# Key chunks moved ahead of value chunks, and both halves of a triangular substitution on one engine

**Profile.** One profiled execution on the slowest core, in us unless ns is written; L12 is line 12 of the kernel. 1 busy time (PEld: TensorE's weight loads), 2 busy tenths in 40 slices (PEclk: granted clock), 3 DMA queues, 4 the chain that ended last, 5 costly groups with the idle time before them and its releaser, 6 DMA issues.

```text
span 556.9 us, 9523 instructions; the slowest of 8 cores (544.9 to 556.9 us)
## 1 busy us (share of the span) xinstructions
PE 486.2 (87%) x4002; PEld 364.6 (65%) x4002; DVE 329.9 (59%) x502; ACT 287.0 (52%) x399; POOL 134.4 (24%) x132
## 2 busy tenths in 40 slices
PE   0659999999999589549948899999997999999995
PEld 0437787877777554237845588888885457777773
DVE  3898767767676038986311433344345568888852
ACT  3735663858585178323411555455533548676731
POOL 0872023131211107970010332333370000000000
PEclk9879999999999899959966899999999999999999
DMA  8910111112321975003986022265207999999601
GB/s 204 293 36 4 38 39 38 39 38 65 70 75 52 232 261 94 0 0 98 139 229 256 2 76 78 78 235 221 78 3 229 302 350 321 335 334 351 268 1 39
DMA packets 39565, 77.98 MB, mean 140 GB/s; under 512 B 30593, under 2 KB 30593, under 8 KB 35169
## 3 DMA queue, kind: packets, MB, share of 16 engines
q1 hardware_dynamic: 36354, 76.97, 44.5%
q10 hardware_dynamic: 3168, 0.39, 0.5%
HBM read 72.77 MB, written 3.67 MB: 137 GB/s over the span
## 4 chain that ended last, share of the span: by engine, by line
PE 72%; DVE 12%; DMA 7%; issue 3%; ACT 3%; ACTq 1%; SPq 0%; POOL 0%; DVEq 0%
PE bank L1331 18%; PE bank L1841 8%; PE bank L1819 5%; PE bank L1686 4%; DMA l_spill<-lst 3%; PE bank L1623 3%; PE bank L1824 3%; PE bank L1787 3%; DVE xs L424 3%; DVE xprod L422 2%; DVE u_lo L963 2%; PE bank L1521 2%; PE bank L1502 2%; DMA xT<-in_xT 2%; PE bank L1373 2%
## 5 line engine op out<-in xcount | busy, mean ns | idle before, releaser
L1331 PE MATMUL bank<-u_hi,w_hi 128*128 128x512 f32 x160 | 66.3, 414 | 20.8 <-DVE u_lo L963 20.8
L1258 DVE TENSOR_TENSOR ff_lo<-ff,ff_hi 128x1024 fp32r<-128x1024 f32 x56 | 64.9, 1221 | 13.8 <-ACT ff_hi L890 13.8
L890 ACT ACTIVATE ff_hi<-ff 128x1024 fp32r<-128x1024 f32 x56 | 54.8, 1050 | 22.0 <-PE bank L1841 16.2
L1331 PE MATMUL bank<-u_lo,w_hi 128*128 128x512 f32 x160 | 65.1, 407 | 0.0
L1331 PE MATMUL bank<-u_hi,w_lo 128*128 128x512 f32 x160 | 65.0, 406 | 0.0
L586 POOL TENSOR_TENSOR wgate_lo<-wgate,wgate_hi 128x512 fp32r<-128x512 f32 x24 | 34.2, 1454 | 95.2 <-ACT wgate_hi L816 95.2
L1331 PEld LDWEIGHTS bank<-u_hi,w_hi 128*128 128x128 f32 x160 | 31.2, 195 | 32.0 <-issue 13.5
L1331 PEld LDWEIGHTS bank<-u_lo,w_hi 128*128 128x128 f32 x160 | 31.2, 195 | 7.5
L1331 PEld LDWEIGHTS bank<-u_hi,w_lo 128*128 128x128 f32 x160 | 31.3, 195 | 6.9
L563 POOL CAST w_hi<-w_raw 128x1024 fp32r<-128x1024 f32 x8 | 9.4, 1180 | 86.5 <-DMA w_raw<-in_w_z 86.5
L1819 PE MATMUL bank<-ff_hi,hT_hi 128*128 128x512 f32 x64 | 25.9, 405 | 0.5 <-ACT hT_hi L916 0.5
(11 more groups left out here) (329 smaller groups left out, 1161.2 us busy)
## 6 DMA issues: line engine op xcount, KB each, us to landing
ff<-in_w_ff_up SPq DMA_DIRECT2D x8, 2048.0 KB, 11.8
ff<-in_w_ff_down SPq DMA_DIRECT2D x8, 2048.0 KB, 12.0
wgate<-in_w_gate SPq DMA_DIRECT2D x8, 1024.0 KB, 5.9
w_raw<-in_w_z SPq DMA_DIRECT2D x10, 512.0 KB, 3.7
own_slot<-in_w_own SPq DMA_DIRECT2D x5, 1024.0 KB, 7.9
xT<-in_xT SPq DMA_DIRECT2D x8, 512.0 KB, 12.3
wout<-in_w_out SPq DMA_DIRECT2D x2, 2048.0 KB, 15.0
wo_mla<-in_w_o_mla SPq DMA_DIRECT2D x1, 2048.0 KB, 13.8
```

Of the source, the lines that this page charges most:

```text
L890: nc.scalar.activation(ff_hi[n % FF_HIS][:, piece], ff[n % FF_SLOTS][:, piece], ACT.Copy).then_inc(s_wh, 1)
L1258: nc.vector.tensor_tensor(ff_lo[n % FF_SLOTS][:, piece], ff[n % FF_SLOTS][:, piece], ff_hi[n % FF_HIS][:, piece].bitcast(F32), ALU.subtrac ...
L1331: ins = mm(ps[2 * b + g], st[b][:, k, :], mv[:, k, t], start=(k == 0 and m == 0), stop=(k == KD - 1 and m == 2))
```

**Starting point.**

| what | value |
|---|---|
| time, median of 3 runs | 563.97 us (560.93 to 566.0) |
| the profiled execution: its own time, and its span | 558.83 us, 556.9 us |
| cores, spans | 544.9 to 556.9 us |
| TensorE busy | 486.2 us (87%) |
| VectorE busy | 329.9 us (59%) |
| ScalarE busy | 287.0 us (52%) |
| GpSimd busy | 134.4 us (24%) |
| DMA | 77.98 MB, mean 140 GB/s |

**Task.**

```python
u = rms_norm(h, norm_mix); proj = u @ w_in
z_rwkv, c_q, c_kv, k_rope, gate_a, gate_b = _split(proj, IN_SIZES)
zr, zk, zv, zw, za, zg = _split(token_shift(z_rwkv, mu_shift), RWKV_SIZES)
def step(state, inp):                       # RWKV-7, over all tokens
    r_t, w_t, k_t, v_t, a_t, b_t = inp
    sa = jnp.einsum('bhvk,bhk->bhv', state, a_t)
    state = (state * w_t[:, :, None, :] + sa[..., None] * b_t[:, :, None, :]
             + v_t[..., None] * k_t[:, :, None, :])
    return state, jnp.einsum('bhvk,bhk->bhv', state, r_t)
# latent attention: softmax(causal(q @ k^T)) @ v, with q from c_q, and k, v from c_kv
h = h + (sigmoid(gate_a) * y_a + sigmoid(gate_b) * y_b) @ w_out
h = h + jnp.square(jax.nn.relu(rms_norm(h, norm_ffn) @ w_ff_up)) @ w_ff_down
```

**Patch.** The projection takes its chunks in another order: keys 0, values 0, keys 1, values 1, keys 2, keys 3, values 2, values 3, latent. The sums and the L products are placed anew among them, in part midway through a chunk, and the last L products stand ahead of the latent's projection. Their store is issued by the sync queue, and `lp` is loaded right behind it, ahead of own-token weights 2 to 4 and the up-projection weights. VectorE substitutes both halves in one 4-D operation; 5 rows stand before the own tokens' third r chunk, 2 more before `cT`, 10 more before the rotation of q, 7 more before the scores, and the last 7 behind head 0. GpSimd keeps only memsets there. The two halves are stored together.

```diff
-ROWS_BEFORE_Q = 11
-ROWS_BEFORE_SCORES = 22
-ROWS_OF_HEAD = 4
-HEADS_WITH_ROWS = -((ROWS_BEFORE_SCORES - BL + 1) // ROWS_OF_HEAD)
+ROWS_BEFORE_R, ROWS_BEFORE_C, ROWS_BEFORE_Q, ROWS_BEFORE_SCORES = 5, 7, 17, 24
...
+K_AT, V_AT = (1, 3, 5, 6), (2, 4, 7, 8)
+
+
 def k_chunk(c):
-    return 1 + 2 * c
+    return K_AT[c]
 
 
 def v_chunk(c):
-    return 2 + 2 * c
+    return V_AT[c]
 
...
-        slots = [place(x, f"own_slot{n}", [P, 8 * KB]) for n, x in enumerate((190.125, 22, 30, 198.125, 62))]
+        slots = [place(x, f"own_slot{n}", [P, 8 * KB]) for n, x in enumerate((190.125, 176.0625, 22, 198.125, 62))]
...
-        def identity(ops, chain, eng, b):
-
-            chain(eng, ops.memset(xs[b][:], 0.0))
-            chain(eng, ops.memset(xs[b][:].rearrange("p s t -> p (s t)")[:, 0:BL * BL:BL + 1], 1.0))
-
-        def substitute(eng, ops, chain, b, rows):
-
-            eng.wait_ge(s_lp, 16)
+        def identity():
+
+            dch(nc.vector, nc.vector.memset(xs[:], 0.0))
+            dch(nc.vector, nc.vector.memset(xs[:].rearrange("p b s t -> p b (s t)")[:, :, 0:BL * BL:BL + 1], 1.0))
+
+        def substitute(rows):
+
             for r in rows:
                 cols, later_rows = r + 1, BL - 1 - r
-                shape = [P, cols, later_rows]
-                prod = xprod[:, b, 0:cols * later_rows].rearrange("p (s t) -> p s t", t=later_rows)
-                later = xs[b][:, 0:cols, r + 1:BL]
-                chain(eng, ops.tensor_tensor(prod, lp[:, b, r, r + 1:BL].unsqueeze(1).to_broadcast(shape),
-                                             xs[b][:, 0:cols, r:r + 1].to_broadcast(shape), ALU.mult))
-                chain(eng, ops.tensor_tensor(later, later, prod, ALU.add))
+                shape = [P, 2, cols, later_rows]
+                prod = xprod[:, 0:2 * cols * later_rows].rearrange("p (b s t) -> p b s t", b=2, t=later_rows)
+                later = xs[:, :, 0:cols, r + 1:BL]
+                dch(nc.vector, nc.vector.tensor_tensor(prod, lp[:, :, r, r + 1:BL].unsqueeze(2).to_broadcast(shape),
+                                                       xs[:, :, 0:cols, r:r + 1].to_broadcast(shape), ALU.mult))
+                dch(nc.vector, nc.vector.tensor_tensor(later, later, prod, ALU.add))
 
...
-                    if w >= 8:
-                        store_l(sp, sp, w - 8)
+                    if w >= 7:
+                        store_l(sp, sp, w - 7)
...
                 sp.wait_ge(s_pj, NZ - 1)
                 load_own(0)
+                sp.wait_ge(s_ek, RC)
+                load_own(1)
+                store_l(sp, sp, 3)
+                for b in range(2):
+                    sp.wait_ge(s_ls[b], 16 * 12)
+                sp.dma_start(lp[:].rearrange("p b s t -> p (b s t)"),
+                             l_dram[:].rearrange("c e i m b s t -> (c e i m) (b s t)")).then_inc(s_lp, 16)
                 sp.wait_ge(s_pj, NZ)
-                load_own(1)
-                store_l(sp, sp, 2)
                 for n in range(2, OWN_LOADS):
                     load_own(n)
                 sp.dma_start(w_uk[:], a["w_uk"]).then_inc(s_u, 16)
                 sp.dma_start(w_uq[:], a["w_uq"]).then_inc(s_u, 16)
                 sp.dma_start(w_uv[:], a["w_uv"]).then_inc(s_u, 16)
-                for b in range(2):
-                    sp.wait_ge(s_ls[b], 16 * 12)
-                sp.dma_start(lp[:].rearrange("p b s t -> p (b s t)"),
-                             l_dram[:].rearrange("c e i m b s t -> (c e i m) (b s t)")).then_inc(s_lp, 16)
...
+                for b in range(2):
+                    sp.dma_start(x_dram[:, :, b].rearrange("n m s t -> (n m) (s t)"), xs[:, b].rearrange("p s t -> p (s t)")).then_inc(s_xst, 16)
+                sp.dma_start(x11_dram[:].rearrange("n m t s -> (n m) (t s)"), zt[:].rearrange("p t s -> p (t s)")).then_inc(s_xst, 16)
+                sp.wait_ge(s_xst, 48)
                 sp.wait_ge(s_xz, 1)
                 for m in range(2):
                     sp.dma_start(xall[CH * m:CH * m + BL, :, BL:CH], l21_dram[m].rearrange("s c n t -> s (c n) t")).then_inc(s_xl, 16)
-                sp.wait_ge(s_xd[0], 1)
-                sp.dma_start(x_dram[:, :, 0].rearrange("n m s t -> (n m) (s t)"), xs[0][:].rearrange("p s t -> p (s t)")).then_inc(s_xst[0], 16)
-                sp.dma_start(x11_dram[:].rearrange("n m t s -> (n m) (t s)"), zt[:].rearrange("p t s -> p (t s)")).then_inc(s_xst[0], 16)
-                sp.wait_ge(s_xst[0], 32)
-                load_blocks(0)
-                sp.wait_ge(s_xd[1], 1)
-                sp.dma_start(x_dram[:, :, 1].rearrange("n m s t -> (n m) (s t)"), xs[1][:].rearrange("p s t -> p (s t)")).then_inc(s_xst[1], 16)
+                for b in range(2):
+                    load_blocks(b)
                 for m in range(2):
                     sp.dma_start(x11g[CH * m:CH * m + BL, :, :], x11_dram[:, m].rearrange("n t s -> t n s")).then_inc(s_xl, 16)
-                sp.wait_ge(s_xst[1], 16)
...
-                pool.wait_ge(s_ek, RC)
-                nc.gpsimd.memset(xall[:, :, 0:BL], 0.0).then_inc(s_xz, 1)
-                pool.wait_ge(s_xz, 1)
                 pool.wait_ge(s_op, 1)
                 nc.gpsimd.memset(qT[QH:QH + 1, :, :], 1.0).then_inc(s_q1, 1)
-                pool.wait_ge(s_q1, 1)
-
-                identity(nc.gpsimd, pch, pool, 1)
-                substitute(pool, nc.gpsimd, pch, 1, range(BL - 1))
-                nc.gpsimd.memset(stat[:, 60:61], 0.0).then_inc(s_xd[1], 1)
+                pool.wait_ge(s_op, OUT_G)
+                pool.wait_ge(s_xst, 48)
+                nc.gpsimd.memset(xall[:, :, 0:BL], 0.0).then_inc(s_xz, 1)
...
-                    part_mix(v_chunk(c))
+                    if c != 2:
+                        part_mix((2, 4, None, 7)[c])
+                    if c >= 2:
+                        evac_l(c - 1)
                     act.wait_ge(s_rc, c + 1)
                     ach(act, nc.scalar.activation(rn[:], rn[:], ACT.Ln))
                     nc.scalar.activation(rn[:], rn[:], ACT.Exp, scale=-0.5, bias=eps[:, 2:3]).then_inc(s_rr, 1)
                     act.wait_ge(s_b, c + 1)
                     nc.scalar.activation(iclr[:], iclr[:], ACT.Identity, scale=col("k_a", c), bias=nka[:, c:c + 1]).then_inc(s_ic, 1)
-                    if c:
-                        evac_l(c - 1)
+                    if c == 1:
+                        evac_l(0)
+                part_mix(8)
+                evac_l(RC - 1)
...
                     nc.scalar.activation(own_a[0:n, e % 2, :], ps[e % 4][0:n, 1:OWN + 1], ACT.Copy, scale=omm[0:n, at:at + 1]).then_inc(s_om, 1)
 
...
+                        dve.wait_ge(s_mix, w)
...
                     mix(k_chunk(c), None)
                     sums(c)
                     lo_squares(c)
-                    scale(v_chunk(c))
-                    mix(v_chunk(c), av[:, :, 1, c, :])
+                    if c != 2:
+                        v = (0, 1, None, 2)[c]
+                        scale(v_chunk(v))
+                        mix(v_chunk(v), av[:, :, 1, v, :])
                     normed(c)
                     scaled(c)
+                scale(v_chunk(3))
+                mix(v_chunk(3), av[:, :, 1, 3, :])
                 scale(KV_CHUNK)
...
-                for c in range(RC):
-                    own_mix(OUT_R + c, P, rT[:, c, :])
+                own_mix(OUT_R, P, rT[:, 0, :])
+                own_mix(OUT_R + 1, P, rT[:, 1, :])
+                identity()
+                dve.wait_ge(s_lp, 16)
+                substitute(range(ROWS_BEFORE_R))
+                own_mix(OUT_R + 2, P, rT[:, 2, :])
+                own_mix(OUT_R + 3, P, rT[:, 3, :])
                 dve.wait_ge(s_oe, OUT_G)
                 nc.vector.tensor_tensor(krk[:], krk[:], rT[:], ALU.mult).then_inc(s_rp, 1)
                 nc.vector.tensor_tensor(rT[:], rT[:], edown[:], ALU.mult).then_inc(s_rt, 1)
 
+                substitute(range(ROWS_BEFORE_R, ROWS_BEFORE_C))
                 dve.wait_ge(s_crt, 1)
                 nc.vector.scalar_tensor_tensor(cT[:], zs[:, 1:T + 1], col("kv_norm"), crn[:], ALU.mult, ALU.mult).then_inc(s_ct, 1)
                 own_mix(OUT_G, P, sgT[:, 0, :])
                 own_mix(OUT_G + 1, G_TAIL, sgT[0:G_TAIL, 1, :])
-
-                dve.wait_ge(s_ct, 1)
-                identity(nc.vector, dch, dve, 0)
-                substitute(dve, nc.vector, dch, 0, range(ROWS_BEFORE_Q))
+                substitute(range(ROWS_BEFORE_C, ROWS_BEFORE_Q))
 
                 dve.wait_ge(s_ev, EV["q"] + 1)
                 x1, x2 = qn[:, :, NOPE:NOPE + HROPE], qn[:, :, NOPE + HROPE:QH]
...
                 dch(dve, ins)
                 nc.vector.tensor_tensor(x1, t[0], t[1], ALU.subtract)
...
-                    if hd < HEADS_WITH_ROWS:
-                        first = ROWS_BEFORE_SCORES + hd * ROWS_OF_HEAD
-                        substitute(dve, nc.vector, dch, 0, range(first, min(first + ROWS_OF_HEAD, BL - 1)))
-                    if hd == HEADS_WITH_ROWS - 1:
```

(80 more changed lines are left out.)

**Outcome.** The kernel needs nearly the same time, 0.50% more.

The changed kernel took 564.63 us (median of 20 runs) where the kernel before took 562.11 us in the same series; the ratio is 1.0050, with a 95% interval of 1.0031 to 1.0069. It is slower by about half a per cent. The profiled execution took 564.95 us, its slowest core spanned 563.1 us.

A forecast was written before the change was run, and what follows sets the result against it. Bound by one chain (last L product, stores, `lp`, VectorE's rows, scores), not by any engine's total. Scores 6 us earlier, minus 2.5 in attention, plus 3 to 4 back: about 7 us less, 557 us, between 549 and 565.

The forecast's parts named there:

- The stores and the load of lp: From the last L product in SBUF to `lp` landed: 10 us for the stores, 6 for `lp`, so 9 us less.
- Both halves on VectorE at no cost: Rows ahead of the scores: both halves take VectorE 26 us, 28 with gaps, about what one half cost before.
- the 323 ns for 156 elements: Row operation taken as VectorE alone; with 203 ns for 31 elements it gave about 0.17 us plus 0.96 ns an element.
- TensorE's waits in the projection: Close key chunks make TensorE wait 5 to 10 us ahead of the last L products, which hardly come earlier.
- Scores near 235.5 instead of 241.4 us.: At the first head's scores: the summed effect of the steps ahead of them, 6 us less.
- some us: Ahead of the scores: the delayed weights hold up keys and q by this unspecified amount.
- The way to the other side: Late latent and own-token weights make keys and q release the scores: 568 us; 0.12 for slower by over 1%.
- Seven rows behind the first head: Seven remaining rows plus the transposed copy, near 7 us, fall behind the first head and cost attention about 2.5 us.
- The inverse out of the way earlier, 3 to 4 us back: Inverse stored 10 us earlier, its loads leaving the stretch of TensorE's 5.67 us issue waits: 3 to 4 us back.

**Why the forecast gain did not come.**

The forecast was 7 us less; the kernel took 2.5 us more (564.63 against 562.11 us, ratio 1.005). The main cause: two paths meet at the first score reduction, and the change brings one forward and sets the other back. `lp`, the matrices for the substitution, landed at 193.4 us instead of 208.2 (means over the 8 cores of the profiled executions, as all dates here unless a core is named), but `cT`, the normed latent that keys and values are made of, came at 209.9 us instead of 202.8. The reduction stayed at 239.5 against 239.8, now released by TensorE's scores and not by the substitution. Then attention took 43.8 us instead of 38.4, since seven rows in one block behind the first head made TensorE wait and left it at the lower clock.

- **The stores and the load of lp.** Forecast 9 us less, with 10 us for the stores. Measured 15: on the slowest core it was 5 us from the last L product in SBUF to the issue of `lp` (183.1 to 188.1), where it had been 22 (181.9 to 203.8). The input of the stores came at 183.1 us, hardly later than before, as forecast. But VectorE took the rows up only at 202.3 us, 9 us after `lp` had landed, behind its first two r chunks, which follow the late latent: 6.0 us earlier than before, not 15.
- **Both halves on VectorE at no cost.** Right for the row operations. An operation over 510 elements took 692 ns, where one over 255 took 747 ns while GpSimd substituted beside it. With this part of the change alone in the kernel before, the ratio was 0.996 (0.991 to 1.000). The Trainium skill, "GPSIMD Engine Reference", section 1, Specifications, says that GpSimd's SBUF interfaces are shared with VectorE, with contention for VectorE instructions that have two SBUF inputs. These have two, and the trace agrees: 747 ns beside GpSimd against 692 for twice the elements. The forecast took the 323 ns for 156 elements as VectorE alone, but GpSimd was still at its last short rows there (until 249.5 us); the size holds all the same, as 174 elements took 340 ns with GpSimd idle.
- **TensorE's waits in the projection.** Forecast 5 to 10 us. The waits came as forecast, 5.5 and 4.3 us on the slowest core. But the latent was projected 16.1 us later, since 2.0 us of L products moved in ahead of it and about 5 us of other work ran at the lower clock behind the waits; the forecast put both at nothing. With the two late groups of L products moved behind work that does not need them, 11 of the 16 us went away, so it is their place in TensorE's order that costs, more than that of the key chunks.
- **"Scores near 235.5 instead of 241.4 us."** This is the step that failed. The sum follows VectorE's path alone. That path gave less than half of the 6 us: the rows were done at 237.3 us instead of 239.8 (237.5 instead of 241.4 on the slowest cores), since r, gate and `cT` work that lay ahead of the rows now lies between them. And the other path overtook it. Keys, q and values take TensorE and ScalarE about 30 us from `cT` to the scores: on the slowest cores 201.5 to 230.5 us before, 210.25 to 240.6 after. Before, this path was through 7 to 8 us ahead of the rows on seven cores and 11 us on the slowest. With `cT` 7.1 us late, and the first scores themselves at the lower clock (a granted clock of 0.58 from 237 to 241 us on the slowest core, 1.4 us more), the scores came at 239.4 us instead of 232.1, and VectorE waited 1.8 to 3.3 us for them on every core. In the sum this stands only as "some us", without a date.
- **The way to the other side.** The forecast named this very mechanism, that keys and q and not the substitution release the scores, with 568 us and a chance of 0.12 for slower by over 1%. It came, but not at that price: the reduction was no later than before, the time was 564.63 us, and what made the kernel slower lies for the most part in attention.
- **What holds cT.** Not the latent alone. With the old order put back into the changed kernel the latent ended at 175.7 us, and `cT` still came at 211.7: TensorE waited 16.6 us on the slowest core for r weights that stand behind `lp` in the queue. The kernel was slower (1.012). The rows placed ahead of `cT` hold it too, but little: on the changed kernel's slowest core its last input was ready at 208.3 us, and it began at 210.25, behind two rows. With the last L products behind the latent, the r weights ahead of `lp` and all rows behind `cT`, it came at 199.1 us, and the reduction again did not move (239.4): VectorE's rows then stood behind the gate's mix and its late weights, and began at 211.6 us on the slowest core. So no single part sets the start of the scores. In the changed kernel the two paths end within 1.8 to 3.3 us of each other, and the removal of one could give no more than that. What the scores would do with all weights early and `lp` early as well was not tried.
- **Seven rows behind the first head.** Forecast 2.5 us. Measured 5.4. The block took 7.0 us as forecast, and TensorE waited only 3.35 us, but its granted clock was 0.52 for the next 10.5 us, which cost 5.2 us. With the rows spread over three heads there was no such wait, the clock stayed at 1.00, and attention took 36.2 us instead of 43.8. Before, attention had a smaller such stretch, at its start (0.54 from 244.2 to 248.9 us).
- **The inverse out of the way earlier, 3 to 4 us back.** Nothing came. On the slowest cores the inverse was stored at 251.8 us instead of 257.5, 5.7 us earlier and not 10; on the mean the off-diagonal products up to the copy of attention's branch took 28.4 us, against 28.5. Also, the chain from the finished rows to the landed inverse had taken at most 22 us before, and now has a memset and two loads in it that lay ahead of it. In the changed kernel attention hides that. With spread rows the chain took 31.1 us and was laid bare as a wait of 10.5 us, which ate the gain (1.006); with half of the loads issued by GpSimd as well, the ratio was 0.996. TensorE's waits told as issue in this stretch, 5.7 and 4.5 us before, are 3.3 and 4.2 us after on the slowest cores. The inverse's loads cannot have been their cause, before or after: TensorE waits for all eight of them (`pe.wait_ge(s_xl, 16 * 8)`) before the first of these products. What is the cause, stays open.

The order alone in the kernel before cost 2.7%, with `lp` at 223.5 us, in part since ScalarE's store of the last L products then waited for c_q. The whole change cost 0.5%, with `lp` at 193.4. It differs from that kernel by the queue that stores, by `lp` going first, by the halves and by the rows' places; no run shows how the 2.2% divide among them. The best kernels of the case, 0.996, are not clear of the one before.

**What to carry to other kernels.**

Before a serial input is brought forward, sum every path that meets it at the join, here the 30 us from `cT` to the scores as well as the substitution, and give each its own date. The slack of the path that is left alone bounds the gain, and it is read from every core: here 7 to 8 us on seven, and 11 on the slowest, which alone would have misled. Ask of each load that is put behind the favoured one which engine's instruction order it holds up: three variants here each moved one date by 10 us or more and left the join within 2 us of where it was. Price a wait of TensorE in front of dense matmuls twice, once for itself and once for the lower clock behind it: waits of 5.5, 4.3 and 3.35 us were followed here by 2.8, 2.9 and 5.2 us of extra matmul time.

**What the runs showed of the hardware.**

- Elementwise work on VectorE beside elementwise work on GpSimd ran at roughly half speed: 255 elements took 747 ns, and 270 elements in one 4-D operation with GpSimd idle took 436 ns. It was not so throughout: at 245.9 us of the kernel before, 207 elements took 0.36 us while GpSimd worked on 112 and fewer. A fourth dimension cost nothing to be seen: 135 elements in three dimensions took 0.29 us, 120 in four took 0.28, both with GpSimd idle.
- Loads of small blocks hold the queue that issues them: the two loads of `x11g` kept the sync queue for 2.09 and 2.28 us in the changed kernel, four block loads of the inverse for 8.78 us together, and GpSimd issued the `x11g` loads in 1.06 and 1.21 us. The hold varies much: the four block loads took the sync queue 0.33 to 2.25 us each in the kernel before and 0.33 to 5.77 where two queues loaded.
- TensorE's 64 small L products took 1.09 us at a granted clock of 1.00 and 1.99 us at 0.50, right behind a wait of 4.3 us.
